# Reordering the first products of a residual block: a quarter of the second product, weight rounding and low parts

## What was changed

It changes the order of instructions on three engines and nothing else. TensorE does the first quarter of P2 (both tiles) before fills 8 to 10 instead of after them. ScalarE rounds units 4 and 5 (the P5 weights) after fill 10 instead of after fill 13, and units 6 and 7 (the P6 weights) are placed around the last P5 operand, ahead of all four P6 operands. GpSimd makes the low parts of units 6 and 7 ahead of all four `last_operand` sums, instead of in turn with them.

```diff
@@ GpSimd
             add_unit(pool, 6)
             add_unit(pool, 7)
-            last_operand(0)
             rest_unit(pool, 6)
-            last_operand(1)
             rest_unit(pool, 7)
-            last_operand(2)
-            last_operand(3)
+            for k in range(4):
+                last_operand(k)
@@ TensorE
             first_products(P1, {1: (6,), 2: (7,)})
-            for f in range(8, 11):
-                fill(f)
-            first_products(P2, {1: (11,), 2: (12,), 3: (13, 14, 15)})
+            first_products(P2, {0: (8, 9, 10), 1: (11,), 2: (12,), 3: (13, 14, 15)})
@@ ScalarE
-            for f in range(5, 12):
+            for f in range(5, 11):
                 keep_fill(f)
+            round_unit(act, 4)
+            round_unit(act, 5)
+            keep_fill(11)
             keep_fill(12)
+            round_operand(P5, 0)
             keep_fill(13)
-            round_unit(act, 4)
-            round_operand(P5, 0)
-            round_unit(act, 5)
             round_operand(P5, 1)
             keep_fill(14)
             round_operand(P5, 2)
             keep_fill(15)
+            round_unit(act, 6)
             round_operand(P5, 3)
-            round_unit(act, 6)
-            round_operand(P6, 0)
             round_unit(act, 7)
-            for k in range(1, 4):
+            for k in range(4):
                 round_operand(P6, k)
```

## The program it belongs to

```python
def rms_norm(x, g):
    y = x * lax.rsqrt(jnp.mean(x * x, axis=-1, keepdims=True) + RMS_EPS)
    return y * g

def swiglu(h, w_in, w_out):
    a, b = jnp.split(h @ w_in, 2, axis=-1)
    return (jax.nn.silu(a) * b) @ w_out

# SEQ 1024, D_MODEL 1024, D_FF 2816
x = x + 0.5 * swiglu(rms_norm(x, ffn1_norm), ffn1_w_in, ffn1_w_out)
# then: one projection of rms_norm(x), mLSTM + window attention + memory attention, gated merge,
x = x + merged @ w_out
x = x + 0.5 * swiglu(rms_norm(x, ffn2_norm), ffn2_w_in, ffn2_w_out)
```

## Baseline

| | before |
|---|---|
| time, median of 3 runs | 1060.09 us (1059.75 to 1088.37) |
| the profiled execution | 1059.61 us, span 1057.8 us on its slowest core |
| spans of the 8 cores | 1048.6 to 1057.8 us |
| busy: PE, DVE, ACT, POOL | 97%, 57%, 38%, 46% of the span |
| mean granted clock of TensorE | 0.990 |

### Profiler output for the unedited kernel

One profiled execution on the slowest core, in us unless ns is written; L12 is line 12 of the kernel. 1 busy time (PEld: TensorE's weight loads), 2 busy tenths in 40 slices (PEclk: granted clock), 3 DMA queues, 4 the chain that ended last, 5 costly groups with the idle time before them and its releaser, 6 DMA issues.

```text
span 1057.8 us, 12415 instructions; the slowest of 8 cores (1048.6 to 1057.8 us)
## 1 busy us (share of the span) xinstructions
PE 1023.7 (97%) x4642; PEld 821.1 (78%) x4642; DVE 598.1 (57%) x732; ACT 400.4 (38%) x618; POOL 482.9 (46%) x337
## 2 busy tenths in 40 slices
PE   5789999999999999999999999999999999999998
PEld 4667888888888888888888888778888966636887
DVE  5787435444444435354444535498996263455997
ACT  6543231323223231412323131381531356525775
POOL 3477473746556473745656473687920012100000
PEclk9899999999999999999999999999999998999999
DMA  8442021121202011121202011221321696889993
GB/s 252 113 125 78 4 80 41 40 80 40 80 24 79 18 71 49 40 80 40 80 4 97 20 51 69 81 80 52 128 85 50 214 296 236 260 279 323 334 327 128
DMA packets 33069, 119.81 MB, mean 113 GB/s; under 512 B 3681, under 2 KB 3938, under 8 KB 32882
## 3 DMA queue, kind: packets, MB, share of 16 engines
q1 hardware_dynamic: 32832, 118.87, 33.9%
q10 hardware_dynamic: 178, 0.15, 0.1%
HBM read 118.48 MB, written 0.52 MB: 113 GB/s over the span
## 4 chain that ended last, share of the span: by engine, by line
PE 83%; POOL 6%; DMA 4%; DVE 3%; issue 2%; ACT 1%; SPq 0%; DVEq 0%; POOLq 0%; ACTq 0%
PE pair L877 13%; PE pair L878 13%; PE pair L879 13%; PE pair L832 12%; PE pair L834 12%; PE pair L833 12%; DMA raw<-in_weights 4%; PE pair L1091 2%; PE pair L1274 2%; POOL unit_los L584 1%; POOL third_lo L584 1%; POOL acc L704 1%; PE pair L1299 1%; PE pair L1165 1%; POOL fourth_lo L584 1%
## 5 line engine op out<-in xcount | busy, mean ns | idle before, releaser
L877 PE MATMUL pair<-hs_hi,unit_his 128*128 128x512 f32 x616 | 243.7, 396 | 10.0 <-DVE hs_lo L1742 6.1
L878 PE MATMUL pair<-hs_lo,unit_his 128*128 128x512 f32 x616 | 241.6, 392 | 0.0
L879 PE MATMUL pair<-hs_hi,unit_los 128*128 128x512 f32 x616 | 241.5, 392 | 0.0
L678 POOL TENSOR_TENSOR unit_los<-raw,unit_his 128x512 fp32r<-128x512 f32 x110 | 143.0, 1302 | 97.7 <-ACT unit_his L674 97.7
L1694 DVE SCALAR_TENSOR_TENSOR x<-pair,x 128x512 f32<-128x512 f32 x176 | 120.4, 689 | 90.2 <-PE pair L834 90.2
L877 PEld LDWEIGHTS pair<-hs_hi,unit_his 128*128 128x128 f32 x616 | 116.9, 190 | 39.0 <-DVE hs_lo L1742 8.3
L832 PE MATMUL pair<-u_hi,unit_his 128*128 128x512 f32 x352 | 137.7, 391 | 1.3 <-DVE x L1694 1.0
L834 PE MATMUL pair<-u_hi,unit_los 128*128 128x512 f32 x352 | 137.0, 389 | 0.0
L833 PE MATMUL pair<-u_lo,unit_his 128*128 128x512 f32 x352 | 137.0, 389 | 0.0
L879 PEld LDWEIGHTS pair<-hs_hi,unit_los 128*128 128x128 f32 x616 | 116.8, 190 | 24.6
L878 PEld LDWEIGHTS pair<-hs_lo,unit_his 128*128 128x128 f32 x616 | 117.0, 190 | 23.8
(11 more groups left out here) (450 smaller groups left out, 1743.2 us busy)
## 6 DMA issues: line engine op xcount, KB each, us to landing
raw<-in_weights SPq DMA_DIRECT2D x207, 512.0 KB, 5.6
x<-in_xrows SPq DMA_DIRECT2D x8, 512.0 KB, 10.9
x<-in_xT SPq DMA_DIRECT2D x8, 512.0 KB, 10.1
memx<-in_memT SPq DMA_DIRECT2D x1, 1024.0 KB, 6.1
out_x<-y_out SPq DMA_DIRECT2D x2, 256.0 KB, 2.0
cst<-in_constants SPq DMA_DIRECT2D x1, 257.0 KB
cols<-in_columns SPq DMA_DIRECT2D x1, 98.0 KB, 2.9
p_sw<-in_pos ACTq DMA_DIRECT2D x1, 96.0 KB
```

Source lines behind the costliest of these rows:

```text
L678: eng.tensor_tensor(unit_slot(j)[1], unit_whole(j), unit_slot(j)[0], ALU.subtract).then_inc(unit_ready, 1)
L877: pe.matmul(dst, hi[:, w], hs_hi[:, i, k, :], start=k == 0 and i not in CHAINED, stop=False, skip_group_check=True)
L878: pe.matmul(dst, hi[:, w], hs_lo[:, i, k, :], start=False, stop=False, skip_group_check=True)
L879: return pe.matmul(dst, lo[:, w], hs_hi[:, i, k, :], start=False, stop=k == 3, skip_group_check=True)
```

## A guess before measuring

In the first 62 us TensorE was taken to wait for operands the other engines make. P5 up to 5.5 us earlier, P3 about as much, kept to the end: 1060.1 less about 5 us, 1055.0 us, range 1051.5 to 1058.5.

## On the chip

Run time went down by 0.71%.

The changed kernel took 1053.67 us (median of 5 runs, 1051.91 to 1097.52) against 1060.09 us before. The ratio is 0.9929 with a 95% interval of 0.9909 to 0.9948, which is 7.5 us less (5.5 to 9.6); by the 2% rule it counts as the same. The few runs far above the median on either side are disturbed ones, and the ratio leaves them out.

A forecast was written before the change was run, and what follows sets the result against it.

The forecast's parts named there:

- The quarter fits into the gap and the fills don't slip: Before fill 8: P2's first quarter, six matmuls, fits TensorE's 3.04 us gap; the three fills still start near 28.33.
- The clock stays up: Behind the shorter gap the clock, 0.50 from 28 to 32 us, should stay up more of the time.
- P5 starts up to 5.5 us earlier: VectorE finishes P5's first low part at 37.2 against 42.65; about 3.5 us are left if the clock stays low.
- Behind P5 everything only moves along: From P5 to P3 VectorE's unchanged order sets the pace, so P3's start at 62.23 moves by about as much as P5's.
- GpSimd's low parts hold up P6 by 2 us: Strongest way to a slower kernel: P5 starts as before, P6 about 2 us late, 1062 us; slower by over 2%: 0.01.

## Looking back

### Why the prediction was right in size and direction, and where it missed

All times here are from the start of fill 8 (the transposes that wait for the last scaled rows) to the first matmul of product P5, P6 or P3, mean of the 8 cores unless a core is named.

The main cause of the gain is ScalarE's new order, above all that it rounds the two P5 weights right behind fill 10. With the clock held up by throwaway matmuls and TensorE's order as before, ScalarE's order alone shortened the way from fill 8 to P3 from 31.09 to 26.99 us, 4.1 of the 6.7 us that the whole change gains there. The rest, each added to what stands before it:

| step | fill 8 to P3, us | gain |
|---|---|---|
| before, mean of 8 cores | 32.85 | |
| clock held by six throwaway matmuls | 31.09 | 1.8 |
| P5 weights rounded after fill 10 | 28.49 | 2.6 |
| the rest of ScalarE's order | 26.99 | 1.5 |
| the P2 quarter in place of the throwaway matmuls | 26.51 | 0.5 |
| GpSimd's low parts ahead of the last operand's sums | 26.18 | 0.3 |

These 6.7 us agree with the whole kernel's 7.5 us (5.5 to 9.6) and with the mean span, which fell by 6.6 us.

The sizes depend on what stands already. ScalarE's part alone gave 4.1 us and TensorE's part alone (the P2 quarter moved) 3.1 us, together 6.3. Added as the second of the two, ScalarE's part gave 3.3 us and TensorE's 2.2, so ScalarE's is the larger either way. The last two rows contain one thing more: in the kernel with both parts three cores had a low clock in P6 (0.57 to 0.59 from 48 to 52 us). On the five that did not, P3 came at 26.34 us, which makes the moved quarter worth 0.65 us and GpSimd's order 0.16.

- **The range and the size.** Forecast 1055.0 us, measured 1053.67. Against the measured ratio the forecast gain of 5 us was 2.5 us short, just below the interval. That it came so near is in part luck: the gain at P5 was put up to 0.9 us too high against the mean, and the 2.1 us that were gained behind P5 were put at nothing.
- **The quarter fits into the gap and the fills don't slip: right.** The gap ahead of fill 8 went from 3.04 to 1.37 us on the slowest core with the quarter in it, and it is left at 0.19 to 1.39 us on all eight.
- **The clock stays up: right.** It was 0.50 to 0.72 on seven cores in the 28 to 34 us stretch and is 1.00 on all eight. The forecast put the price of a low clock at some 2 us (a P5 start 5.5 us earlier against 3.5); held by throwaway matmuls the clock gave 1.8 us. What was not seen is that one core already had it, so that slower and faster cores differed by 2.8 us there.
- **P5 starts up to 5.5 us earlier: right for a core that had the low clock** (14.37 to 8.78 us behind fill 8, 5.6 us). As forecast, VectorE runs the fill sums without a break and goes straight on to the first low part. The mean is 4.6 us, and 2.8 us on the core that had kept its clock. The forecast named the two early weights but not the first P5 operand, which ScalarE now rounds ahead of fill 13; with the clock held, P5 came at 10.41 us with the early weights alone and at 9.02 with the rest of ScalarE's order, so up to 1.4 us of the gain at P5 may hang on that operand, which was not moved by itself.
- **Behind P5 everything only moves along: the step that failed.** It held that VectorE sets the pace there with an unchanged order, so that P3 gains about what P5 gains. P3 gained 2.1 us more. P5 to P6 fell from 9.27 to 8.40 us, and P6 to P3 from 10.24 to 9.01. VectorE's order was unchanged but its times were not. Before, it stood still in P6 for 1.2 us until GpSimd had made a sum of the last operand, because GpSimd had begun 12 us behind fill 8; that wait is gone. And two of its P5 low parts now take 0.68 us where they took 1.1, since GpSimd is idle beside them. Two rows of VectorE before (core 5), and two after (core 4):

```profile
43.23 1.11 DVE L1742 TENSOR_TENSOR hs_lo<-hs_sums,hs_hi 128x512 fp32r<-128x512 f32 x1
...
54.87 1.68 DVE L1742 TENSOR_TENSOR hs_lo<-hs_sums,hs_hi 128x512 fp32r<-128x512 f32 x1 [1.26 <-POOL hs_sums L788]
```
```profile
39.81 0.68 DVE L1738 TENSOR_TENSOR hs_lo<-hs_sums,hs_hi 128x512 fp32r<-128x512 f32 x1
...
52.23 1.73 DVE L1738 TENSOR_TENSOR hs_lo<-hs_sums,hs_hi 128x512 fp32r<-128x512 f32 x1
```

- **What each part is worth.** The forecast led with the moved quarter. Alone it gave 3.1 us, of which 1.8 are the clock (what six throwaway matmuls in the same gap gave), and it left the 2.32 us gap ahead of P5 as it was. ScalarE's order alone gave 4.1 us. The forecast had both in one sum and did not split it.
- **GpSimd's low parts hold up P6 by 2 us (the way to a slower kernel): did not happen.** The full change with GpSimd's order put back was 0.3 us slower at P3. GpSimd had begun some 9 us earlier and was never late.

The traces show how GpSimd lengthens a low part. Of all low parts with two SBUF inputs that stand in a row of their own before 60 us, in the eight kernels of these runs and on all cores, the 63 that began with GpSimd idle took 0.67 to 0.69 us. The 225 that began beside a GpSimd instruction with 0.18 to 1.18 us still to run, and whose end the rows show (it is the last of its row), took 0.73 to 1.73 us: every one ended 0.54 to 0.56 us behind the end of that instruction. It is the same the other way round: GpSimd's own 128x512 instruction took 1.27 to 1.31 us with no low part beside it, and when it began during one it ended 1.14 to 1.17 us behind it (104 cases). VectorE's fill sums, which read one operand from PSUM, took 0.73 to 0.75 us with GpSimd at work or idle. The Trainium skill, "SBUF — State Buffer", section "SBUF: two separate sides", says that VectorE and GpSimd share a port pair which is "an **exclusive lock**, not a bandwidth split": an instruction of VectorE with two SBUF inputs and one of GpSimd that reads SBUF don't overlap there, the later one waits. The traces agree: the later one was held until the other had ended, however long that still took.

### What to carry to other kernels

When an engine stands idle for 12 us, look at which instruction of another engine's list it waits for and whether that one could run earlier; here two roundings of 0.6 us, placed behind three copies they had nothing to do with, held up GpSimd and through it VectorE. The order of an engine's list is itself a wait: put first what another engine needs first. Where several engines take turns, price each stretch of the chain by its own interval from a common anchor on every core, because spans (here 1048.6 to 1057.8 us) hide steps of a microsecond that the anchor shows to 0.05 us where the clock is the same.

### What the runs showed of the hardware

- The same idle gap of 3.04 us on TensorE was followed by a granted clock of 0.50 to 0.72 on six cores and of 1.00 on another, in one execution (the eighth core had 4.12 us and 0.57). Six matmuls put into the gap (1.66 us) kept it at 1.00 on all eight.
- In these runs a low clock cost time only where TensorE set the pace. The changed kernel has a gap of 2.5 us ahead of P6, and in the 46 to 52 us stretch the clock was 0.72 or 0.73 on four cores and 1.00 on the other four. P3 came 26.17 to 26.20 us behind fill 8 on all eight, since VectorE, busy without a break, sets the pace there. The stretch on cores 0 and 2 of the changed kernel (columns as above):

```profile
46.00:52.00 6.00, 4.96 (x18) 3.14 (x18) 6.00 (x6) 0.63 (x1) 6.00 (x4) 1.00 1.00 322
...
46.00:52.00 6.00, 5.85 (x18) 4.10 (x17) 6.00 (x6) 1.63 (x3) 6.00 (x5) 0.72 0.67 208
```

  With GpSimd's order put back, P6 began 1.2 us later and VectorE's last low part of P6 took 0.68 us instead of 1.73. There a clock of 0.57 to 0.59 on three cores (48 to 52 us) did cost: 26.66 to 26.87 us against 26.32 to 26.36 on the five at 1.00, all behind the same gap of 2.5 us ahead of P6.

- One form of instruction on VectorE (128x512, two SBUF inputs) took from 0.67 to 1.73 us: 0.67 to 0.69 with GpSimd idle, else until 0.54 to 0.56 us behind the end of the GpSimd instruction that was already running.
